# Linear attention of a two-layer encoder: both chunks of a tile in one pass of products, on alternating halves of the array, with three places for the states

### Which function is being tuned?

```python
def gla_chunked(q, k, v, log_a, s0):
    ...
    def step(s, inp):
        qi, ki, vi, bi = inp
        b_last = bi[:, :, -1:, :]
        q_dec = qi * jnp.exp(bi)
        k_inv = ki * jnp.exp(-bi)
        k_to_end = ki * jnp.exp(b_last - bi)
        att = jnp.where(mask, jnp.einsum('bhik,bhjk->bhij', q_dec, k_inv), 0.0)
        o = jnp.einsum('bhik,bhkv->bhiv', q_dec, s) + jnp.einsum('bhij,bhjv->bhiv', att, vi)
        s_new = jnp.exp(b_last[:, :, 0, :])[..., None] * s + jnp.einsum('bhjk,bhjv->bhkv', k_to_end, vi)
        return s_new, o
...
    o = rms_norm(o, g_onorm.reshape(GLA_HEADS, GLA_DV)).reshape(B, L, D_V)
    y = (o * jax.nn.silu(r)) @ w_out
```

### What was edited?

The two chunks of a tile are handled together. A "kvp" step multiplies keys with values for two heads and both chunks, taking rows 0 to 63 and rows 64 to 127 of the array in turn, and VectorE makes both following states of the two heads. An "o" step makes the output of the whole tile, with the columns 0 to 63 and 64 to 127 in turn for the two chunks. The states rotate through three places; the third lies in memory of x, so the load that brings x back waits for the last state and output. The stream products change their order in a step, and all steps that use the two banks wait for the step before to be wholly taken. CORE is rearranged.

```diff
 CORE = (("ends", 0), ("r", 0), ("ends", 1), ("ends", 2), ("ends", 3), ("r", 1), ("scores", 4),
-        ("kv", 0, 0), ("out", 0), ("r", 2), ("kv", 0, 1), ("out", 1), ("kv", 1, 0), ("scores", 0), ("r", 3), ("kv", 1, 1), ("r", 4),
-        ("chunk", 0), ("chunk", 1), ("scores", 1), ("r", 5), ("chunk", 2), ("turn", 0, 0), ("chunk", 3), ("turn", 0, 1), ("r", 6),
-        ("out", 2), ("kv", 2, 0), ("r", 7), ("kv", 2, 1), ("out", 3), ("kv", 3, 0), ("scores", 2), ("r", 8), ("kv", 3, 1),
-        ("turn", 1, 0), ("r", 9), ("turn", 1, 1), ("chunk", 4), ("chunk", 5), ("scores", 3), ("turn", 4, 0), ("r", 10), ("turn", 4, 1),
-        ("r", 11), ("chunk", 6), ("turn", 2, 0), ("chunk", 7), ("turn", 2, 1), ("r", 12), ("r", 13), ("turn", 3, 0),
+        ("kv", 0, 0), ("out", 0), ("r", 2), ("kv", 0, 1), ("out", 1), ("kv", 1, 0), ("scores", 0), ("r", 3), ("kv", 1, 1),
+        ("scores", 1), ("kvp", 0, 0), ("r", 4), ("kvp", 0, 1), ("r", 5), ("o", 0),
+        ("kvp", 1, 0), ("r", 6), ("kvp", 1, 1), ("turn", 0, 0), ("r", 7), ("turn", 0, 1), ("o", 1),
+        ("out", 2), ("kv", 2, 0), ("r", 8), ("kv", 2, 1), ("out", 3), ("scores", 2), ("kv", 3, 0), ("r", 9), ("kv", 3, 1),
+        ("turn", 1, 0), ("scores", 3), ("turn", 1, 1), ("kvp", 2, 0), ("r", 10), ("kvp", 2, 1), ("turn", 4, 0), ("turn", 4, 1), ("o", 2),
+        ("kvp", 3, 0), ("r", 11), ("kvp", 3, 1), ("o", 3), ("turn", 2, 0), ("r", 12), ("turn", 2, 1), ("r", 13), ("turn", 3, 0),
         ("gate", 0), ("gate", 1), ("r", 14), ("turn", 3, 1), ("gate", 2), ("gate", 3), ("gate", 4), ("gate", 5), ("gate", 6),
...
-    return (what == "kv" and n[1] == 1) or (what == "chunk" and n[0] % 2 == 1)
+    return what == "o" or (what == "kv" and n[1] == 1)
 _NORMS = [(what, n[0]) for what, *n in CORE if is_norm(what, n)]
 SO_NORMED = [_NORMS.index(("kv", h)) + 1 for h in range(HEADS)]
-O_NORMED = [_NORMS.index(("chunk", 2 * t + 1)) + 1 for t in range(PROMPT // P)]
+O_NORMED = [_NORMS.index(("o", t)) + 1 for t in range(PROMPT // P)]
 TURNS = [tuple(n) for what, *n in CORE if what == "turn"]
...
         qm = at("qm", o_sq + 6144, [HEADS, 2, P])
-        S = at("S", o_gate, [2, HEADS, DV])
+        S = [at("S0", o_gate, [HEADS, DV]), at("S1", o_gate + 4096, [HEADS, DV]), at("S2", o_x + 16384, [HEADS, DV])]
         km = (kend[:, 4], at("km_odd", o_diag, [SG])[:])
...
+        s_mid = sem("s_mid")
...
             return slice(t * P, (t + 1) * P)
+        def state(c):
+            return S[(c + 1) % 3]
...
                 sp.wait_ge(sem_, 16 * HEADS // 2)
+            sp.wait_ge(s_done, 8)
+            sp.wait_ge(o_full, 4)
             sp.dma_start(x[:].rearrange("p k n -> p (k n)"), a["x_spill"]).then_inc(x_back, 16)
...
+            def kv_free(step):
+                if before(step, "kv"):
+                    pe.wait_ge(ss_done, 4 * before(step, "kv"))
+                if before(step, "kvp"):
+                    pe.wait_ge(s_done, before(step, "kvp"))
             def stream_states(h, i):
-                for q in (2 * i, 2 * i + 1):
-                    n = 4 * h + q
-                    if n == 8:
-                        pe.wait_ge(s_done, before(("kv", 2, 0), "chunk"))
-                    if n >= 2:
-                        pe.wait_ge(ss_done, 2 * (n - 1))
-                    rows_ = slice(32 * q, 32 * q + 32)
-                    for odd in range(2):
-                        last = pe.matmul(ps[:, KV_BANK + q % 2, odd * DV:(odd + 1) * DV], km[odd][rows_, tile(h)],
-                                         vv[rows_, 4, h * DV:(h + 1) * DV], start=True, stop=True)
-                    last.then_inc(skv_full, 1)
+                kv_free(("kv", h, i))
+                for odd in range(2):
+                    for q in (2 * i, 2 * i + 1):
+                        rows_ = slice(32 * q, 32 * q + 32)
+                        ins = pe.matmul(ps[:, KV_BANK + q % 2, odd * DV:(odd + 1) * DV], km[odd][rows_, tile(h)],
+                                        vv[rows_, 4, h * DV:(h + 1) * DV], start=True, stop=True)
+                        if odd:
+                            ins.then_inc(skv_full, 1)
...
                 elif h == 3:
-                    pe.wait_ge(o_normed, O_NORMED[1])
+                    pe.wait_ge(o_normed, O_NORMED[before(("out", 3), "o") - 1])
                 if h >= 2:
...
-            def chunk(c):
-                t, odd = divmod(c, 2)
-                r0 = CHUNK * odd
-                mine = slice(r0, r0 + CHUNK)
-                if c == 0:
+            def keys_values(t, p):
+                kv_free(("kvp", t, p))
+                if t == 0 and p == 0:
                     pe.wait_ge(cleared, 3)
-                else:
-                    pe.wait_ge(s_done, c)
-                pe.wait_ge(ss_done, 4 * before(("chunk", c), "kv"))
+                for h in (2 * p, 2 * p + 1):
+                    for odd in range(2):
+                        rows_ = slice(CHUNK * odd, CHUNK * odd + CHUNK)
+                        last = pe.matmul(ps[:, KV_BANK + odd, (h % 2) * DV:(h % 2 + 1) * DV], kend[rows_, t, tile(h)],
+                                         vv[rows_, t, h * DV:(h + 1) * DV], start=True, stop=True)
+                last.then_inc(kv_full, 1)
+            def frames_out(t):
+                pe.wait_ge(att_done, t + 2)
+                pe.wait_ge(o_normed, O_NORMED[t] - 1)
                 for h in range(HEADS):
-                    last = pe.matmul(span(KV_BANK, D)[:, h * DV:(h + 1) * DV], kend[mine, t, tile(h)],
-                                     vv[mine, t, h * DV:(h + 1) * DV], start=True, stop=True)
-                last.then_inc(kv_full, 1)
-                pe.wait_ge(att_done, t + 2)
-                if not odd:
-                    pe.wait_ge(o_normed, O_NORMED[t] - 1)
+                    pe.matmul(span(O_BANK, D)[:, h * DV:(h + 1) * DV], att[:, t % 2, tile(h)], vv[:, t, h * DV:(h + 1) * DV],
+                              start=(h % 2 == 0), stop=False, skip_group_check=True)
+                pe.wait_ge(s_mid, 2 * t + 2)
                 for h in range(HEADS):
-                    out = span(O_BANK, D)[:, h * DV:(h + 1) * DV]
-                    if not odd:
-                        pe.matmul(out, att[:, t % 2, tile(h)], vv[:, t, h * DV:(h + 1) * DV], start=(h % 2 == 0), stop=False, skip_group_check=True)
-                for h in range(HEADS):
-                    out = span(O_BANK, D)[mine, h * DV:(h + 1) * DV]
-                    last = pe.matmul(out, qk[:, h, c * CHUNK:(c + 1) * CHUNK], S[:, c % 2, h, :], start=False, stop=True, skip_group_check=True)
+                    for odd in range(2):
+                        c = 2 * t + odd
+                        out = span(O_BANK, D)[CHUNK * odd:CHUNK * odd + CHUNK, h * DV:(h + 1) * DV]
+                        last = pe.matmul(out, qk[:, h, c * CHUNK:(c + 1) * CHUNK], state(c)[:, h, :], start=False, stop=True, skip_group_check=True)
                 last.then_inc(o_full, 1)
...
                 pe.wait_ge(o_normed, max(SO_NORMED) if t == 4 else O_NORMED[t])
-                if n >= 2:
-                    pe.wait_ge(o_normed, SO_NORMED[2])
-                else:
-                    pe.wait_ge(o_normed, SO_NORMED[0])
+                pe.wait_ge(o_normed, SO_NORMED[2 if CORE.index(("out", 2)) < CORE.index(("turn", t, i)) else 0])
                 if n:
...
                     stream_out(*n)
-                elif what == "chunk":
-                    chunk(*n)
+                elif what == "kvp":
+                    keys_values(*n)
+                elif what == "o":
+                    frames_out(*n)
                 elif what == "r":
...
                         if t >= 2:
-                            dve.wait_ge(o_full, 2 * t - 2)
+                            dve.wait_ge(o_full, t - 1)
                         masked(t + 1, t % 2, 1)
...
                         normed(4, [h])
-                elif what == "chunk":
-                    c, = n
-                    t, odd = divmod(c, 2)
-                    dve.wait_ge(kv_full, c + 1)
-                    if c:
-                        dve.wait_ge(o_full, c)
-                        dve.wait_ge(s_done, c)
-                    for h in range(HEADS):
-                        last = dve.scalar_tensor_tensor(S[:, 1 - odd, h, :], S[:, odd, h, :], elast[:, h, c:c + 1],
-                                                        span(KV_BANK, D)[:, h * DV:(h + 1) * DV], ALU.mult, ALU.add)
-                    last.then_inc(s_done, 1)
-                    if odd:
-                        normed(t, list(range(HEADS)))
-                    if c == 7:
-                        lo(U_OUT1)
+                elif what == "kvp":
+                    t, p = n
+                    dve.wait_ge(kv_full, 2 * t + p + 1)
+                    if t:
+                        dve.wait_ge(o_full, t)
+                        dve.wait_ge(s_done, 2 * t + p - 1)
+                    else:
+                        dve.wait_ge(x_spilled, 16 * 2)
+                    for odd in range(2):
```

(21 more changed lines are left out.)

### What does the profiler show before the change?

How to read it: one execution, slowest core, us unless ns; L and a number is a source line. 1 busy time by engine, 2 the same in 40 slices (tenths; PEclk the granted TensorE clock), 3 DMA queues, 4 the chain that set the end, 5 groups by cost and what they waited for, 6 DMA issues and landing times.

```text
span 1419.9 us, 20894 instructions
## 1 busy us (share of the span) xinstructions
PE 1373.9 (97%) x9097; PEld 1306.4 (92%) x9097; DVE 818.7 (58%) x951; ACT 531.0 (37%) x752; POOL 388.7 (27%) x304
## 2 busy tenths in 40 slices
PE   7999999999999999989999999998999999999996
PEld 6998989999999999978899778998989898989996
DVE  5256576865655556476433454657685565655644
ACT  6123252542434334333344222325244252433344
POOL 2241143333333233122001110023342333324304
PEclk9999999999999999999999999999999999999999
DMA  7322123122221222333131411412312222122231
GB/s 234 102 68 68 59 77 119 60 90 90 80 99 61 90 69 81 125 121 134 60 120 60 149 60 64 173 61 76 118 63 97 80 90 89 60 90 89 90 119 75
DMA packets 92074, 131.50 MB, mean 93 GB/s; under 512 B 2560, under 2 KB 76108, under 8 KB 91215
## 3 DMA queue, kind: packets, MB, share of 16 engines
q1 hardware_dynamic: 87328, 108.64, 22.8%
q0 software_dynamic: 3808, 19.42, 4.0%
q10 hardware_dynamic: 846, 2.11, 0.4%
HBM read 114.42 MB, written 15.74 MB: 92 GB/s over the span
## 4 chain that ended last, share of the span: by engine, by line
PE 78%; DVE 13%; ACT 4%; issue 3%; POOL 2%; DMA 0%; DVEq 0%; SPq 0%; ACTq 0%; POOLq 0%
PE ps L571 25%; PE ps L562 16%; PE ps L652 8%; PE ps L607 6%; PE ps L1079 4%; PE ps L823 4%; PE ps L808 4%; PE ps L766 4%; POOL x L2190 2%; DVE wl L1140 1%; DVE wl L1302 1%; PE ps L1052 1%; PE ps L1065 1%; DVE up L1369 1%; DVE up L1348 1%
## 5 line engine op out<-in xcount | busy, mean ns | idle before, releaser
L1140 DVE TENSOR_TENSOR wl<-stage,wh 128x2048 fp32r<-128x2048 f32 x54 | 130.9, 2424 | 80.5 <-ACT wh L1794 44.4
L2259 POOL TENSOR_TENSOR wsum<-stage 128x512 f32<-128x512 f32 x36 | 46.7, 1298 | 401.4 <-DVE wl L1302 250.5
L1785 ACT ACTIVATE wh<-stage 128x2048 fp32r<-128x2048 f32 x44 | 84.0, 1908 | 166.3 <-PE ps L562 95.3
L1302 DVE TENSOR_TENSOR wl<-wsum,wh 128x2048 fp32r<-128x2048 f32 x36 | 82.5, 2291 | 30.1 <-ACT wh L1814 29.8
L1880 ACT ACTIVATE gate<-ps 128x320 f32<-128x320 f32 x72 | 31.3, 435 | 143.0 <-PE ps L571 143.0
L1295 DVE TENSOR_TENSOR wbl<-stage,wbh 128x1024 fp32r<-128x1024 f32 x36 | 44.4, 1233 | 67.2 <-ACT wbh L1804 67.2
L562 PE MATMUL ps<-xh,wh 128*128 128x320 f32 x320 | 73.3, 310 | 3.9 <-DVE qk L1146 2.4
L562 PE MATMUL ps<-xl,wh 128*128 128x320 f32 x320 | 72.9, 309 | 0.0
L562 PE MATMUL ps<-xh,wl 128*128 128x320 f32 x320 | 72.9, 309 | 0.0
L607 PE MATMUL ps<-wh,xh 128*128 128x256 f32 x240 | 68.1, 284 | 0.0
L607 PE MATMUL ps<-wh,xl 128*128 128x256 f32 x240 | 67.9, 283 | 0.0
(11 more groups left out here) (369 smaller groups left out, 4548.1 us busy)
## 6 DMA issues: line engine op xcount, KB each, us to landing
stage<-w_ffn_gate SPq DMA_DIRECT2D x22, 1024.0 KB, 5.2
stage<-w_ffn_up SPq DMA_DIRECT2D x22, 1024.0 KB, 5.2
stage<-w_ffn_down SPq DMA_DIRECT2D x22, 1024.0 KB, 5.0
stage<-w_in_odd SPq DMA_DIRECT2D x12, 1024.0 KB, 5.3
x_spill<-x POOLq DMA_DIRECT2D x3, 2560.0 KB, 9.1
x<-x_spill SPq DMA_DIRECT2D x3, 2560.0 KB, 10.4
stage<-w_in_even SPq DMA_DIRECT2D x6, 1024.0 KB, 5.0
stage<-w_out_even SPq DMA_DIRECT2D x4, 1024.0 KB, 5.1
```

The source lines that it names most:

```text
L1140: dve.tensor_tensor(wl[:, s].rearrange("p k c -> p (k c)"), stage[:, s, :], f32(wh[:, s].rearrange("p k c -> p (k c)")), ALU.subtract).the ...
L1302: dve.tensor_tensor(wsl[:, u % 2, :], wsum[:].rearrange("p i c -> p (i c)"), f32(wsh[:, u % 2, :]), ALU.subtract).then_inc(w_lo, 1)
L1785: act.activation(wsh[:, u % 2, :], flat_stage(u), ACT.Copy).then_inc(w_hi, 1)
```

### What were the times without the change?

| | before |
|---|---|
| median of 3 runs | 1421.42 us (1420.46 to 1423.56) |
| profiled execution, its own time | 1421.9 us |
| its span | 1419.9 us |
| PE busy | 1373.9 us (97%), 9097 matmuls |
| PE weight loads | 1306.4 us (92%) |
| DVE busy | 818.7 us (58%) |
| ACT busy | 531.0 us (37%) |
| POOL busy | 388.7 us (27%) |
| granted TensorE clock, mean | 0.994 |
| chain that ended last | PE 78%, DVE 13%, ACT 4%, issue 3%, POOL 2% |

### What was expected?

The prediction took TensorE as the limit where the change acts: 1421.4 us less 14 us of overlapped products plus some 8 us of new waits gives 1415.4 us, range 1409.5 to 1420.

### Did it help?

Run time stayed within half a per cent, down by 0.32%.

| | before | after |
|---|---|---|
| median | 1421.93 us (6 runs, 1420.46 to 1423.56) | 1418.07 us (6 runs, 1414.80 to 1419.34) |
| ratio of after to before | | 0.9968, 95% interval 0.9956 to 0.9981 |
| profiled execution, its own time | 1421.9 us | 1414.89 us |
| its span | 1419.9 us | 1413.1 us |
| granted clock, mean of the span | 0.994 | 0.991 |

By the ratio the kernel became 0.32% faster, 4.5 us of 1421.9, with an interval of 2.7 to 6.3 us; the two medians lie 3.9 us apart. Two of the six runs after took 1414.8 and 1414.9 us, the other four 1418.0 to 1419.3; the profile is one of the two.

The account below looks back on a forecast made before the run.

Parts of the forecast that it names:

- TensorE bounds the stretch: From the first r piece to the first output-projection unit: TensorE's pieces follow without a gap, so every microsecond saved or waited counts.
- The halves overlap two at a time: Chunk products on row or column halves: 128 records at 0.133 us take 17.1 us, 13.2 less; 14 us taken as removed.
- The reordered stream products: Stream products on quarters of rows or columns: reordering gives at most 1 us, as they overlap already.
- The price: New TensorE waits because a pair's banks are free only after VectorE's state update, behind the previous tile's norm: some 8 us.
- two waits of 2.1 us each behind the norm: TensorE between the frames of tiles 0 and 2 and the next tile's second pair: two waits of about 2.3 us.
- The first pair of tile 2: Comes soon behind a stream update that a 2.28 us split of weights delays: a wait of about 1.5 us.
- the two turns: Two turns back to back on TensorE: a wait of about 0.5 us.
- the first pair: The first pair of products of keys with values: a wait of about 0.5 us.
- the stream update after tile 1: After tile 1 there are 6.0 us of work on TensorE, leaving a wait of 0.8 us.
- four state updates: On VectorE, after the norm: said to take 1.66 us, giving 6.8 us with the norm's 5.06 and the handover.
- The sum 1421.4 - 14 + 8 = 1415.4 us: Whole kernel: time before, less work removed, plus new waits, gives 1415.4 us; chance of faster 0.83.
- The strongest way to the other side: Only column halves overlap, not row halves: 7 us saved against 8 to 9 of waits, 1423 us; slower overall had chance 0.05.

### Why was the prediction right, and what its sum left out?

The main cause of the measured outcome: the products of the two chunks, on different halves of the array, run two at a time, which takes 13.7 us off TensorE's work in the attention (122.15 to 108.45 us); 7.3 us of this come back as waits of TensorE, of which 4.2 are for a state update that stands behind the norm on VectorE; and in five of the six traces of kernels in this order one or two of the waits are followed by a dip of the granted clock to 0.50, which cost 1.6 us where it was measured. The stretch is thus 6.4 us shorter in one execution (115.71 us) and 4.8 in another (117.32 against 122.15); the ratio 0.9968 says 4.5 us, with 2.7 to 6.3 as its interval.

- *TensorE bounds the stretch.* Right: it was busy for 122.15 of 122.15 us before.
- *The halves overlap two at a time, 14 us are removed.* Right, and measured apart. With the keys and values of both chunks taken on rows 0 to 63 (the second chunk's own left out), a pair of 8 records took 1.92 us in place of 1.06 to 1.13, and the kernel rose to 1424.89 us, 6.3 us by the ratios; with the outputs of both chunks put on columns 0 to 63, a tile's 16 records took 3.61 us in place of 1.90, and the kernel rose to 1425.20 us, 7.0 us. Either one more than undoes the net gain. The two groups fell from 31.4 to 16.9 us, 1.86 times denser. That is 14.5 us; with the streams it would be 15.1, but 13.7 is what TensorE lost, as more of its full-array pieces now stand behind products on halves (3.72 us in place of 3.52). The trace agrees with the Trainium skill, "TensorEngine Tiling (Array Packing)", Overview, which gives up to 2x where a dimension is 64 or less, and with the same page's Tiling Modes, by which different tiles of the array run their loads and products in parallel.
- *The reordered stream products give at most 1 us.* Right: 11.0 to 10.4 us. They had overlapped in the order of four records and four records.
- *The price is 8 us.* Right in sum (7.3) and in its main part: two waits of 2.1 us each behind the norm, 2.3 forecast. The first pair of tile 2 waited 1.3 us (1.5 forecast), the two turns 0.8 (0.5), the first pair 0.6 (0.5), and the stream update after tile 1 only 0.2 (0.8), as the work ahead of it took some 6.4 us and not 6.0; the small ones erred both ways. The forecast took 1.66 us for four state updates where its row reads 1.64, which changes nothing. With the norm of two tiles moved behind the state update on VectorE, the waits went and the kernel took 1411.74 us, 5.4 less than the changed kernel beside it; the interval of its ratio, 0.9915 to 0.9945, lies below that of the changed kernel.
- *The sum 1421.4 - 14 + 8 = 1415.4 us.* It forecast a gain of 6.0 us. The ratio says 4.5 and the medians 3.9; as the interval of 2.7 to 6.3 us holds the 6.0, the shortfall is not clear of noise. Both terms were a little too large (14 for 13.7, 8 for 7.3), which nearly cancels. What the sum had at nothing is the clock. In a second execution it stood at 0.50 right after a wait of 2.1 us, and the work, not the waits, grew by 1.6 us. In the attention five traces of kernels with the norm first show such a dip, once or twice, against none in the first trace, none in the one with the waits for the norm removed and none before. The Trainium skill, "TensorE: Matmul & The Clock Gate", HAM oscillation — how this bites in real kernels, describes a TensorE that is throttled again after waits between bursts of work. The trace agrees in kind, but the waits in that page's example take 3 to 5 us, and here the clock fell behind waits of 2.1 us.
- *How near the forecast came.* The traced execution took 1414.89 us, half a microsecond from the forecast, and part of that is luck: its attention began 1.1 us earlier than in the trace before, ahead of any changed step. The two executions of 1414.8 and 1414.9 us had a mean granted clock of 0.991, the other four 0.987 to 0.989, so the spread among the six fits the clock; where in the span it fell in those four is not known, as they were not traced. Nor is it shown that the clock makes the shortfall in the median. In the later session its mean was 0.9902 over six executions of the changed kernel and 0.9905 over 21 of the kernel before; at 1.4 us for 0.001 of mean clock, an estimate for a TensorE that is always busy, that is under 0.5 us.
- *The strongest way to the other side was that the row halves do not overlap.* They do: eight records of a pair take 1.06 to 1.13 us on two halves and 1.92 on one.

What is open: that a dip follows from the wait rests on where the dips stand in the traces and on their absence without the long waits, in a single trace of that kernel; dips elsewhere in the span occur in every trace, and why the first execution has none in the attention is not known.

### What carries over to other kernels?

Products that use half of the rows or columns can be paired with products on the other half for nearly twice the rate, and strict alternation is not needed: what counts is that few products of one half stand ahead of the other. Here four records ahead cost nothing, and eight cost half of the overlap. When TensorE gets faster inside a tight order, look at what each engine does between two of its products: here an update that needed nothing of the norm stood behind it on VectorE and gave back 4.2 us of the 13.7 won as waits, 5.4 by the medians. In a stretch that had no wait at all, price a new wait of 2 us at more than its length, since the work behind it may run at half the clock: here this followed five of ten such waits, and cost 1.6 us where it was measured.

### What did the runs show of the hardware?

- Records of the two halves overlap up to a limited distance. For the columns: 16 records take 3.61 us on one half, 1.90 alternating, 2.81 with eight of the one ahead of eight of the other. For the rows: 8 records take 1.92 us on one half, 1.06 alternating, 1.07 with four ahead of four. With eight ahead of eight, the second half's first record starts beside the fifth of the first half (815.70 us), so before three that stand ahead of it in the program.
- Of the ten waits of 2.1 us in five traces (the changed kernel twice, the two kernels with the order of the halves changed, the one with the outputs on one column half), five were followed within 1.4 us by a granted clock of 0.50. Of nine waits of 1.3 us two were, both in the trace with the keys and values on one row half, 1.6 and 2.2 us behind the wait; the single one in the kernel with the norm moved was not.
- A piece of 24 full-array records took 3.71 to 3.73 us directly behind products on halves or quarters of the array, and 3.51 or 3.52 behind full-array ones, in the chains before and after.
